# A hybrid backbone kernel: gate tiles at the end of the projection, a split q load, and statistics woven into the norm stage

## The chip, the cores and the metric

The kernel runs on one NeuronCore of a Trainium2 chip. The metric is the device time of one execution in microseconds. The engines are TensorE (PE, with its weight loads as PEld), VectorE (DVE), ScalarE (ACT), GpSimd (POOL) and SyncE (SP); each runs its own instructions in order, and they meet only at semaphores. Loads and stores are issued here from the queues of SP and ACT.

## The reference

Two layers are applied to a latent stream of 1024 tokens and a context stream of 256, both 1024 wide. Each layer normalises both streams with a modulation computed from `c` and `c_ctx`, projects them once, runs three groups of heads on the result, and joins them in one output projection with a gated residual. Cut to what matters here:

```python
def _trunk_layer(h, hc, mod, mod_c, w_in, ...):
    shift, scale, gate = jnp.split(mod[:, None, :], 3, axis=-1)
    u = _layer_norm(h) * (1.0 + scale) + shift
    uc = _layer_norm(hc) * (1.0 + scale_c) + shift_c
    z, xbc, dtr, q, k, v, gd, hp, gh = jnp.split(u @ w_in, IN_SPLITS, axis=-1)
    ...
# group A: bidirectional SSD over conv+SiLU of xbc, gated by silu(z)
# group B: differential attention: two softmax maps of q and k per head, o = (p1 - lam * p2) @ v, gated by silu(gd)
# group C: order-2 Hyena: conv of hp into v, x1, x2, two long filters applied by FFT, gated by silu(gh)
```

In the second layer the context is needed as keys and states only, so its q, gates and Hyena part are not computed there.

## The kernel before

Each layer is a chain of stages: `norm_stage`, `v_dt_stage` (values and SSD steps), `project_stage`, `attention_hyena_stage`, `ssd_stage`, a context Hyena stage in layer 0, and `output_stage`. A stage owns its semaphores and buffers; it ends with a barrier of all engines, so no load or instruction of the next stage starts before the last store of this one has landed.

`norm_stage` (line 188) reads the 10 row tiles of the streams in three batches (`batches`, line 214): two context tiles, then four and four latent tiles. DVE takes the statistics of a batch and normalises it (`statistics`, line 317), with the square root on ACT (line 300). PE multiplies the conditioning with six chunks of `w_ada` (`modulation`, `gate_step`), DVE adds the bias row to each chunk (`modulation`, line 336). After chunks 0 to 3 PE turns shift and scale onto the partitions (line 418), DVE copies them to `modT` (line 362), and the 24 items follow, eight per batch: PE turns a block of the normalised rows (`turn`), ACT writes the modulated block rounded to `u_hi` (line 290) and, for five items in eight, unrounded to `u` (line 294); DVE writes the remainder to `u_lo` (`remainders`, line 342) and for the other three items computes `u` itself (line 350). Chunks 4 and 5 are multiplied in sixteen single steps after items (`gate_after`). DVE's order is written out at lines 354 to 368. SP's order of loads (lines 263 to 282) puts the last rows `load_h(2)` ahead of chunk 4, and the bias row of chunk 3, `load_ba(3)`, behind it; at the end SP stores the gate part `mod_dram` and waits for it.

`project_stage` (line 535) goes through 52 tiles of 128 columns. The order of the tiles is the list `runs` handed over at line 2825: eight `rope` tiles (q, k), four plus eight `gate` tiles, sixteen `conv_silu`, eight `conv`, and four pairs of a `keep` gate and a `conv_gated` tile. For each tile PE runs 8 x 3 passes (`PASSES`, split operands) over up to three pieces of 512 columns. A gate tile is then one SiLU on ACT (line 831) and a store; a convolution tile is a copy on ACT (lines 840, 842), four or five DVE operations (lines 989 to 1000) and a store from ACT's queue (line 860). Between the tiles the Hyena filters are computed and transformed in chunks (16 in layer 0, 8 in layer 1): PE, DVE, ACT, POOL and SP each have such steps. `weave` (line 470) places them by a table of costs per tile and per step, in which a gate tile costs DVE nothing and a convolution 6.0 or 7.3; it is tried with four spacings between an engine's result and PE's next step, and the first that leaves no PE step after the last tile is taken (lines 558 and 559).

`attention_hyena_stage` goes through units of one head and one tile of 128 queries, latent tiles first, with Hyena steps between them. For head 0 SP loads q, the rounded k and its remainder for both maps into partitions 0 to 63, and ACT's queue the second parts into 64 to 127 (`load_scores`, line 1418). Then SP issues the first Hyena rows, waits until all of these scores' loads have landed (line 1459), and only then issues v, the gate rows, the matrices `fwd` and the second Hyena rows (lines 1461 to 1463), filter spectra, and the loads of head 1. PE starts the scores of a map when its six loads are there (line 1504). Hyena rows are turned by PE and copied by ACT (line 1653) in fixed slots (`TURN_IN`).

Of the kernel before, what the change touches and what calls it, by code (L numbers as in the profile page):

```python
# [8 lines left out]
F32 = mybir.dt.float32  # L9
# [5 lines left out]
ALU = mybir.AluOpType  # L15
# [3 lines left out]
P = 128  # L19
# [168 lines left out]
def norm_stage(nc, tag, u_hi, u_lo, ident, src_lat, src_ctx, c, c_ctx, w_ada, b_ada, mod_dram, w_in, wdt_s):  # L188
# [4 lines left out]
    with stage(nc, tag + "c_in", tag + "wada_first", tag + "wada0", tag + "wada1", tag + "wada2", tag + "bada0", tag + "bada1", tag + "cond_ready",  # L193
# [37 lines left out]

        def affine(n):
            b, k = items[n]
            side = 1 if b else 0
            return modT[:, KD + k, side:side + 1], modT[:, k, side:side + 1]

        with nc.Block() as block:
# [47 lines left out]
            def _(act):  # L285
# [12 lines left out]
                for b, t in enumerate(batches):  # L298
# [15 lines left out]
            def _(dve):  # L314
                step = 0

                def statistics(b):
                    nonlocal step
                    dve.wait_ge(h_in[b], 16)
                    for t in batches[b]:  # L320
                        for i in range(2):
                            dve.bn_stats(st[:, t, i], xn[:, t, i * BANK:(i + 1) * BANK]).then_inc(dve_step, 1)
# [6 lines left out]
                    dve.tensor_scalar(mv[:, 1, ts], mv[:, 1, ts], LN_EPS, None, ALU.add).then_inc(var_ready, 1)  # L329
                    dve.wait_ge(std_ready, b + 1)  # L330
                    dve.reciprocal(mv[:, 3, ts], mv[:, 2, ts]).then_inc(rstd_ready, 1)
                    dve.wait_ge(rstd_ready, b + 1)
                    for t in batches[b]:
                        dve.tensor_scalar(xn[:, t], xn[:, t], mv[:, 0, t:t + 1], mv[:, 3, t:t + 1], ALU.subtract, ALU.mult).then_inc(xn_ready, 1)
# [7 lines left out]
                def remainders(b):  # L342
                    for n in range(KD * b, KD * (b + 1)):
                        k = items[n][1]
                        dve.wait_ge(hi_ready, n + 1)
                        if by_act(n):
                            dve.wait_ge(u_act, acts(n) + 1)
                        else:
                            scale, shift = affine(n)
                            dve.tensor_scalar(u[:, n % 4, 0:width(b)], x_of(n), scale, shift, ALU.mult, ALU.add).then_inc(u_dve, 1)  # L350
                            dve.wait_ge(u_dve, n - acts(n) + 1)
                        dve.tensor_tensor(u_lo[:, k, cols(b)], u[:, n % 4, 0:width(b)], u_hi[:, k, cols(b)], ALU.subtract).then_inc(lo_ready, 1)
# [11 lines left out]
                remainders(0)  # L364
                remainders(1)
                modulation(4)
                remainders(2)
                modulation(5)

            @block.tensor  # L370
            def _(pe):
# [33 lines left out]
                gate_after = [n for n in range(20) if n % 5 != 4]  # L405
# [924 lines left out]
def attention_hyena_stage(nc, tag, layer, first_tile, ident, lam_vecs, qk_d, v_d, gate_d, hp_d, kf_d, fwd_d, inv_d, o_d):  # L1330
# [33 lines left out]
    with stage(nc, tag + "lam_in", tag + "s00_in", tag + "s01_in", tag + "s10_in", tag + "s11_in", tag + "v0_in", tag + "v1_in",  # L1364
# [3 lines left out]
               *(tag + "u%d_in" % c for c in range(4)), *(tag + "x%d_in" % c for c in range(4)), *(tag + "k%d_in" % c for c in range(2)), tag + "kn_in",  # L1368
# [4 lines left out]
        u_in, x_in, k_in = sems[25:29], sems[29:33], sems[33:35]  # L1373
        (kn_in, mats_in, rows_turned, rows_copied, dft_step, r_ready, x_mm, prod_step, y_ready, q_mm, q_copied, back_done, pool_step, z_step, out_ready, hy_stored) = sems[35:]
# [1491 lines left out]
```

## Time and profile before

| | us |
|---|---|
| median of 3 runs | 3764.7 |
| lowest and highest of them | 3757.56 and 3769.51 |
| profiled execution | 3763.57 |
| its span in the trace | 3761.8 |

| engine | busy us | share of the span |
|---|---|---|
| PE (matmul) | 3348.2 | 89% |
| PE weight loads, beside PE | 2728.6 | 73% |
| DVE | 2404.3 | 64% |
| ACT | 1104.9 | 29% |
| POOL | 994.6 | 26% |

The shares are means over stages with different limits. A view by stretch shows for each engine the busy time within it and the clock granted to TensorE as a share of its full 2.4 GHz (0.50 is 1.2 GHz). In a timeline each row is an instruction, or some of one kind merged, with its start, its duration, and in brackets how long the engine sat idle before it and what released it; rows of SPq and ACTq are issues of loads and stores, not the transfers.

### The profile page before, as it was taken

How to read it: one execution, taken by the hardware profiler on the slowest of the kernel's cores; microseconds unless marked ns; L12 is line 12 of the kernel's file. 1: busy time of each engine (PE TensorE's matmuls, PEld its weight loads, DVE VectorE, ACT ScalarE, POOL GpSimd, SP SyncE). 2: the span in 40 equal slices, each digit the busy share in tenths (PEclk: the TensorE clock that was granted, in tenths of full speed). 3: DMA queues.
4: the chain of work that ended last, by engine and by line, in shares of the span. 5: the costliest groups of instructions: out<-in, count | busy, mean ns of one | idle time of the engine just before them, and what ended most of it. 6: DMA issues, size and time to landing. Idle time of an engine off the chain costs nothing. (4 is left out here: it accounts for less than half of the span.)

```text
span 3761.8 us, 47984 instructions
## 1 busy us (share of the span) xinstructions
PE 3348.2 (89%) x18164; PEld 2728.6 (73%) x18164; DVE 2404.3 (64%) x3965; ACT 1104.9 (29%) x2003; POOL 994.6 (26%) x790
## 2 busy tenths in 40 slices
PE   6999999999958887996997989999999588868798
PEld 2787888888848876665783677888888488845577
DVE  4134566765448996996665324556875489969755
ACT  3112222212335555332210311222221355523321
POOL 0033334342202222211220023433343022232111
PEclk9999999999979998998998999999999799989899
DMA  5354232223171331434426155322332633133441
GB/s 204 79 158 147 82 93 90 92 85 103 57 216 43 98 102 60 161 117 154 140 79 229 54 128 171 97 87 82 108 97 75 205 93 96 43 114 114 142 147 62
DMA packets 416681, 423.57 MB, mean 113 GB/s; under 512 B 57168, under 2 KB 353104, under 8 KB 415298
## 3 DMA queue, kind: packets, MB, share of 16 engines
q1 hardware_dynamic: 369316, 314.17, 28.8%
q10 hardware_dynamic: 47136, 106.32, 8.0%
q8 instruction: 146, 2.39, 0.3%
q14 instruction: 83, 0.68, 0.1%
HBM read 287.76 MB, written 124.01 MB: 109 GB/s over the span
## 5 line engine op out<-in xcount | busy, mean ns | idle before, releaser
L778 PE MATMUL l_p_acc<-l_u_hi,l_w_hi 128*128 128x512 f32 (+1 forms) x2208 | 606.0, 376 | 29.8 <-ACT l_p_stg L842 16.1
L778 PE MATMUL l_p_acc<-l_u_hi,l_w_lo 128*128 128x512 f32 (+1 forms) x2208 | 588.3, 368 | 0.0
L778 PE MATMUL l_p_acc<-l_u_lo,l_w_hi 128*128 128x512 f32 (+1 forms) x2208 | 587.1, 367 | 0.0
L778 PEld LDWEIGHTS l_p_acc<-l_u_hi,l_w_hi 128*128 128x128 f32 x2208 | 383.7, 189 | 106.8 <-issue 33.2
L693 POOL TENSOR_TENSOR l_w_hi<-l_wt,l_p_zero 128x1024 fp32r<-128x1024 f32 x100 | 199.3, 1993 | 925.1 <-PE l_p_acc L778 758.1
L778 PEld LDWEIGHTS l_p_acc<-l_u_hi,l_w_lo 128*128 128x128 f32 x2208 | 381.2, 189 | 71.9
L778 PEld LDWEIGHTS l_p_acc<-l_u_lo,l_w_hi 128*128 128x128 f32 x2208 | 381.3, 189 | 71.7
L1512 PE MATMUL l_at_pS<-l_at_k_hi,l_at_q 128*128 128x512 f32 (+1 forms) x400 | 166.0, 415 | 125.1 <-ACT l_at_prob L1628 68.9
L1753 DVE TENSOR_REDUCE l_at_nmax<-l_at_pS 128x1 f32<-128x1280 f32 (+1 forms) x144 | 197.4, 1371 | 121.0 <-PE l_at_pS L1513 119.1
L695 POOL TENSOR_TENSOR l_w_lo<-l_wt,l_w_hi 128x1024 fp32r<-128x1024 f32 x100 | 266.4, 2664 | 7.9
L935 DVE TENSOR_TENSOR l_p_R<-l_p_sw,l_p_rs 128x512 f32<-128x512 f32 x72 | 49.7, 690 | 286.4 <-PE l_p_sw L757 286.4
L1628 ACT ACTIVATE l_at_prob<-l_at_pS,l_at_nmax 128x1280 f32<-128x1280 f32 (+1 forms) x144 | 177.2, 1231 | 126.7 <-DVE l_at_nmax L1753 126.2
L1512 PEld LDWEIGHTS l_at_pS<-l_at_k_hi,l_at_q 128*128 128x128 f32 x400 | 79.5, 199 | 163.3 <-ACT l_at_prob L1628 96.5
L2682 POOL TENSOR_TENSOR l_o_sq<-l_o_sq 128x512 f32<-128x512 f32 (+2 forms) x54 | 85.9, 1591 | 338.8 <-ACT l_o_sq L2588 336.0
L1544 PE MATMUL l_at_pO<-l_at_v,l_at_mixT 128*128 128x128 f32 x1312 | 161.3, 278 | 6.7 <-ACT l_at_mixT L1635 6.7
L1544 PEld LDWEIGHTS l_at_pO<-l_at_v,l_at_mixT 128*128 128x128 f32 x1312 | 154.3, 194 | 8.3 <-issue 4.6
L1717 POOL TENSOR_TENSOR l_at_R<-l_at_R,l_at_pt 128x256 f32<-128x256 f32 x48 | 34.9, 727 | 433.8 <-DVE l_at_pt L1792 433.8
L1635 ACT ACTIVATE l_at_mixT<-l_at_pT 128x512 f32<-128x512 f32 (+1 forms) x200 | 103.9, 520 | 140.0 <-PE l_at_pT L1528 139.9
L1513 PE MATMUL l_at_pS<-l_at_k_lo,l_at_q 128*128 128x512 f32 (+1 forms) x400 | 144.3, 368 | 0.0
L2134 POOL TENSOR_TENSOR l_sd_xend<-l_sd_tok,l_sd_mine 128x512 f32<-128x512 f32 x80 | 85.9, 1074 | 213.2 <-ACT l_sd_tok L2089 212.0
L989 DVE TENSOR_SCALAR l_p_cv<-l_p_stg,l_p_taps 128x1281 f32<-128x1281 f32 (+1 forms) x56 | 89.8, 1603 | 77.7 <-ACT l_p_stg L842 77.2
L2160 DVE SCALAR_TENSOR_TENSOR l_sd_state<-l_sd_state,l_sd_mine,l_sd_pS 128x64 f32<-128x64 f32 x576 | 116.7, 275 | 22.0 <-PE l_sd_pS L2000 21.7
(362 smaller groups left out, 7193.2 us busy)
## 6 DMA issues: line engine op xcount, KB each, us to landing
l_wt<-w_in SPq DMA_DIRECT2D x104, 512.0 KB, 3.9
l_n_wa<-w_ada SPq DMA_DIRECT2D x10, 2048.0 KB, 17.0
kf_d<-l_p_R SPq DMA_DIRECT2D x72, 256.0 KB, 3.7
xbc_d<-l_p_fin ACTq DMA_DIRECT2D x28, 640.0 KB, 3.0
l_at_K<-kf_d SPq DMA_DIRECT2D x64, 256.0 KB, 3.1
qk_d<-l_p_late ACTq DMA_DIRECT2D x12, 1280.0 KB, 4.6
l_oT<-o_d SPq DMA_DIRECT2D x10, 1024.0 KB, 6.7
l_sd_fed<-xbc_d SPq DMA_DIRECT2D x72, 128.0 KB, 2.2
```

Of the source, the lines that this page charges most:

```text
L693: pool.tensor_tensor(w_hi[m % 2][:], wt[:, m % 2], zero[:].unsqueeze(2).to_broadcast([P, KD, P]), ALU.add).then_inc(w_rounded, 1)
L695: pool.tensor_tensor(w_lo[m % 2][:], wt[:, m % 2], w_hi[m % 2][:], ALU.subtract).then_inc(w_split, 1)
L778: mm = pe.matmul(acc[:, a:a + w], (w_hi, w_lo)[wp][m % 2][:, k], (u_hi, u_lo)[up][:, k, t0 + c:t0 + c + w], start=(k == n == 0), stop=(k = ...
L989: dve.tensor_scalar(cv[:, lo:], stg[:, lo + 1:T + 2], taps[:, 1, tile:tile + 1], taps[:, 3, tile:tile + 1], ALU.mult, ALU.add).then_inc(co ...
L1512: pe.matmul(out, q_s[:, s, m, q * P:(q + 1) * P], k_hi[:, s, m, c:c + w], start=True, stop=False)
L1513: mm = pe.matmul(out, q_s[:, s, m, q * P:(q + 1) * P], k_lo[:, s, m, c:c + w], start=False, stop=True)
L1544: mm = pe.matmul(pO[:, 0:P], mixT[:, kt], v_s[:, h % 2, kt], start=(kt == 0), stop=(kt == keys(q) // P - 1))
L1628: act.activation(prob[:, (2 * n + m) % 3, 0:keys(q)], pS[:, m * T:m * T + keys(q)], ACT.Exp, bias=nmax[:, n % 2, m:m + 1], accum_out=sums[ ...
L1635: act.activation(mixT[:, 4 * b:4 * b + w // P].rearrange("p a b -> p (a b)"), pT[:, 0:w], ACT.Copy).then_inc(turned_copied, 1)
L1753: dve.tensor_reduce(nmax[:, n % 2, m:m + 1], pS[:, m * T:m * T + keys(q)], AX.X, ALU.max, negate=True).then_inc(maxed, 1)
L2134: pool.tensor_tensor(xend[:, c], x, mine[:, g % 2, 0, c].unsqueeze(3).to_broadcast([P, 2, HPG, HD]), ALU.mult).then_inc(end_scaled, 1)
L2160: last = dve.scalar_tensor_tensor(state[:, s, d, nxt, h], state[:, s, d, c, h], mine[:, s, 1, c, d, h:h + 1], pS[:, d * BANK + h * HD:d * ...
```

## The change

There are three edits. In `norm_stage`, DVE no longer takes the statistics of the last four row tiles before modulation chunk 3 but after `modT`: a half-sum follows each of the first eight remainders, the variances and the inverse follow the items 7 and 8, and a normalised tile follows each of the items 9 to 12; chunk 4 is read after those, and chunk 5 after item 20 instead of at the end. ACT's square root for that batch stands behind item 8. In the projection two of the eight z gate tiles move from before the convolutions to the very end. In attention the loads of q for head 0 bring only the 256 latent columns of the first two units; the rest of q (and in layer 0 the context's columns) is loaded by SP behind its wait for the scores' loads, and PE waits for it at the third unit.

```diff
@@ norm_stage
+        gate_after = [n for n in range(20) if n % 5 != 4]
...
+                deviation(0)
+                deviation(1)
                 act.wait_ge(modT_ready, 1)
                 for n in range(len(items)):
                     turned(n)
+                    if n == KD:
+                        deviation(2)
...
-                statistics(0)
+                rows(0)
                 modulation(0)
                 modulation(1)
-                statistics(1)
+                rows(1)
                 modulation(2)
-                statistics(2)
                 modulation(3)
                 dve.wait_ge(modT_mm, 1)
                 dve.tensor_copy(modT[:].rearrange("p a b -> p (a b)"), pT[:, 0:4 * KD]).then_inc(modT_ready, 1)
                 dve.wait_ge(modT_ready, 1)
-                remainders(0)
-                remainders(1)
-                modulation(4)
-                remainders(2)
-                modulation(5)
+                last = batches[2]
+                dve.wait_ge(h_in[2], 16)
+                for n in range(KD):
+                    remainder(n)
+                    half_sums(last[n // 2], n % 2)
+                variances(2)
+                remainder(KD)
+                inverses(2)
+                for i, t in enumerate(last):
+                    remainder(KD + 1 + i)
+                    normalise(t)
+                modulation(FRONT)
+                for n in range(KD + 1 + len(last), len(items)):
+                    remainder(n)
+                    if n == gate_after[-1] + 2:
+                        modulation(FRONT + 1)
@@ attention_hyena_stage
+        first_q = slice(CTX, CTX + 2 * P)
+        rest_q = [slice(CTX + 2 * P, T)] + ([slice(t0, CTX)] if t0 < CTX else [])
+
+        def load_rest(queue, m, part):
+
+            lo, at = AD * m, slice(AD * part, AD * (part + 1))
+            for cols in rest_q:
+                queue.dma_start(q_s[at, 0, m, cols].bitcast(F32), qk_d[part, lo:lo + AD, cols]).then_inc(q_rest_in, 16)
+
         def load_scores(queue, h, m, part):
 
             s, lo, at = h % 2, P * h + AD * m, slice(AD * part, AD * (part + 1))
-            queue.dma_start(q_s[at, s, m, t0:].bitcast(F32), qk_d[part, lo:lo + AD, t0:]).then_inc(score_in[s][m], 16)
+            cols = slice(t0, T) if h else first_q
+            queue.dma_start(q_s[at, s, m, cols].bitcast(F32), qk_d[part, lo:lo + AD, cols]).then_inc(score_in[s][m], 16)
...
                 for m in range(2):
                     sp.wait_ge(score_in[0][m], 96)
+                for m in range(2):
+                    for part in range(2):
+                        load_rest(sp, m, part)
                 load_values(0)
...
+                    if n == 2 and m == 0:
+                        pe.wait_ge(q_rest_in, 64 * len(rest_q))
@@ hybrid_backbone
-                                   ("gate", GD0, 4, t0, gate_d, None), ("gate", Z0, 8, t0, gate_z, None), ("conv_silu", XBC0, 12, 0, xbc_d, 0), ("conv_silu", XBC0 + 12 * P, 4, t0, xbc_d[1536:2048], 12),
+                                   ("gate", GD0, 4, t0, gate_d, None), ("gate", Z0, 6, t0, gate_z, None), ("conv_silu", XBC0, 12, 0, xbc_d, 0), ("conv_silu", XBC0 + 12 * P, 4, t0, xbc_d[1536:2048], 12),
...
+                                  + [("gate", Z0 + 6 * P, 2, t0, gate_z[6 * P:], None)],
```

`rows`, `half_sums`, `variances`, `inverses` and `normalise` are the pieces of the former `statistics`, with the same instructions; `remainder(n)` is one turn of the former loop in `remainders`.

## Rows read from the trace of the kernel before

**Rows 1.** Busy time by stretch: engines' busy us (instructions), PEclk, DMA share, GB/s. Projection.

```profile
169.00:1057.00 888.00, 858.10 (x4620) 736.10 (x4620) 487.00 (x583) 193.53 (x235) 298.59 (x180) 0.99 0.33 99
```

**Rows 2.** Timeline of DVE, layer 0's norm stage: start, duration, instruction, idle before.

```profile
43.06 4.84 DVE L322 BATCH_NORM_STATS2 l_n_st<-l_n_xn 128x6 f32<-128x512 f32 x8 [1.27 <-DMA l_n_xn<-x]
...
51.81 0.67 DVE L339 SCALAR_TENSOR_TENSOR l_n_mod<-l_n_pm,l_n_ba 2x512 f32<-2x512 f32 x1
...
56.27 0.96 DVE L352 TENSOR_TENSOR l_u_lo<-l_n_u,l_u_hi 128x256 fp32r<-128x256 f32 x1 [1.65 <-ACT l_n_u L294]
...
87.85 0.67 DVE L339 SCALAR_TENSOR_TENSOR l_n_mod<-l_n_pm,l_n_ba 2x512 f32<-2x512 f32 x1
```

**Rows 3.** Timelines of SP's queue and of PE, layer 0's norm stage.

```profile
31.68 7.72 SPq L253 DMA_DIRECT2D l_n_ba<-b_ada  x1
...
90.89 0.95 SPq L1043 DMA_DIRECT2D l_v_wv<-w_in  x2
...
37.88 7.03 PE L377 MATMUL l_n_pm<-l_n_wa,l_n_cond 128*2 128x512 f32 x16 [3.60 <-DMA l_n_wa<-w_ada]
```

**Rows 4.** Busy time by stretch, layer 0's norm stage, as in rows 1.

```profile
44.90:54.40 9.50, 1.87 (x18) 1.85 (x18) 7.24 (x17) 0.21 (x1) 0.00 (x0) 0.74 1.07 374
54.40:60.00 5.60, 5.60 (x12) 1.06 (x12) 2.78 (x4) 1.69 (x4) 3.45 (x2) 0.52 0.09 21
60.00:66.90 6.90, 6.90 (x25) 1.88 (x24) 3.56 (x8) 4.89 (x10) 0.00 (x0) 1.00 0.00 0
66.90:80.10 13.20, 13.20 (x57) 4.91 (x57) 9.75 (x15) 11.37 (x17) 0.00 (x0) 1.00 0.00 0
80.10:88.50 8.40, 3.43 (x22) 2.15 (x20) 6.84 (x11) 6.91 (x10) 0.00 (x0) 0.92 0.00 0
```

**Rows 5.** Timeline of DVE at the change from value stage to projection.

```profile
169.53 0.06 DVE L964 MEMSET l_p_cst<- 128x1 f32 x1 [0.89 <-PEq L167]
```

**Rows 6.** Timeline of DVE, layer 1's norm stage.

```profile
2055.38 4.84 DVE L322 BATCH_NORM_STATS2 l_n_st<-l_n_xn 128x6 f32<-128x512 f32 x8 [1.12 <-DMA l_n_xn<-h_d]
...
2064.14 0.67 DVE L339 SCALAR_TENSOR_TENSOR l_n_mod<-l_n_pm,l_n_ba 2x512 f32<-2x512 f32 x1
```

**Rows 7.** Timeline of ACT and its queue, end of layer 0's projection.

```profile
1029.25 1.24 ACT L831 ACTIVATE l_p_fin<-l_p_acc 128x1280 f32<-128x1280 f32 x1 [4.15 <-PE l_p_acc L778]
...
1045.54 0.39 ACT L840 ACTIVATE l_p_stg<-l_p_acc 128x256 f32<-128x256 f32 x1 [11.74 <-PE l_p_acc L778]
...
1052.68 0.33 ACTq L860 DMA_DIRECT2D hp_d<-l_p_fin  x1
...
1056.74 0.51 ACTq L1421 DMA_DIRECT2D l_at_q<-qk_d  x1
```

**Rows 8.** The same, end of layer 1's projection.

```profile
2918.86 1.02 ACT L842 ACTIVATE l_p_stg<-l_p_acc 128x1024 f32<-128x1024 f32 x1 [9.85 <-PE l_p_acc L778]
...
2924.67 0.33 ACTq L860 DMA_DIRECT2D hp_d<-l_p_fin  x1
```

**Rows 9.** Timeline of SP's queue: stores of the last two filter chunks, layer 0.

```profile
1025.09 0.37 SPq L632 DMA_DIRECT2D kf_d<-l_p_R  x1
...
1044.11 0.37 SPq L632 DMA_DIRECT2D kf_d<-l_p_R  x1
```

**Rows 10.** Timeline of PE: scores of the second map, both layers.

```profile
1077.10 0.80 PE L1512 MATMUL l_at_pS<-l_at_k_hi,l_at_q 128*128 128x512 f32 x1 [4.42 <-DMA l_at_k_lo<-qk_d]
...
2948.38 0.79 PE L1512 MATMUL l_at_pS<-l_at_k_hi,l_at_q 128*128 128x512 f32 x1 [4.52 <-DMA l_at_k_lo<-qk_d]
```

**Rows 11.** Busy time by stretch, start of layer 0's attention, as in rows 1.

```profile
1058.00:1077.00 19.00, 2.50 (x6) 1.82 (x6) 2.38 (x5) 1.62 (x3) 0.00 (x0) 0.50 0.90 242
1079.00:1088.00 9.00, 5.76 (x21) 4.17 (x19) 3.57 (x5) 3.13 (x5) 2.53 (x6) 0.73 1.04 392
1102.00:1112.00 10.00, 8.20 (x63) 7.29 (x62) 8.73 (x16) 6.02 (x15) 2.62 (x7) 1.00 1.02 216
```

**Rows 12.** Timeline of ACT: first copy of the second Hyena rows, layer 0.

```profile
1092.23 0.59 ACT L1653 ACTIVATE l_at_hu<-l_at_pT 128x512 f32<-128x512 f32 x1
```

More of the change, by code:

```diff
@@ L297, in _, with deviation @@
                 act.activation(cond[:], cond[:], ACT.Silu).then_inc(cond_ready, 1)
-                for b, t in enumerate(batches):
+                def deviation(b):
+                    t = batches[b]
                     act.wait_ge(var_ready, b + 1)
                     act.activation(mv[:, 2, t[0]:t[-1] + 1], mv[:, 1, t[0]:t[-1] + 1], ACT.Sqrt).then_inc(std_ready, 1)
+                deviation(0)
+                deviation(1)
                 act.wait_ge(modT_ready, 1)
@@ L315, in _, with half_sums, variances @@
                 step = 0
-                def statistics(b):
+                def half_sums(t, i):
+                    dve.bn_stats(st[:, t, i], xn[:, t, i * BANK:(i + 1) * BANK]).then_inc(dve_step, 1)
+                def variances(b):
                     nonlocal step
[L319 to L322, printed above, removed]
                     for i, t in enumerate(batches[b]):
@@ L329, in statistics, with inverses @@
                     dve.tensor_scalar(mv[:, 1, ts], mv[:, 1, ts], LN_EPS, None, ALU.add).then_inc(var_ready, 1)
+                def inverses(b):
+                    ts = slice(batches[b][0], batches[b][-1] + 1)
                     dve.wait_ge(std_ready, b + 1)
@@ L332, in statistics, with normalise, rows @@
                     dve.wait_ge(rstd_ready, b + 1)
+                def normalise(t):
+                    dve.tensor_scalar(xn[:, t], xn[:, t], mv[:, 0, t:t + 1], mv[:, 3, t:t + 1], ALU.subtract, ALU.mult).then_inc(xn_ready, 1)
+                def rows(b):
+                    dve.wait_ge(h_in[b], 16)
                     for t in batches[b]:
-                        dve.tensor_scalar(xn[:, t], xn[:, t], mv[:, 0, t:t + 1], mv[:, 3, t:t + 1], ALU.subtract, ALU.mult).then_inc(xn_ready, 1)
+                        for i in range(2):
+                            half_sums(t, i)
+                    variances(b)
+                    inverses(b)
+                    for t in batches[b]:
+                        normalise(t)
                 def modulation(j):
@@ L340, in modulation, with remainder @@
                                              1.0 if 2 <= j < 4 else 0.0, ba[:, j % 2], ALU.add, ALU.add).then_inc(mod_ready, 1)
[L342 to L352, printed above, removed]
-                statistics(0)
+                def remainder(n):
+                    b, k = items[n]
+                    dve.wait_ge(hi_ready, n + 1)
+                    if by_act(n):
+                        dve.wait_ge(u_act, acts(n) + 1)
+                    else:
+                        scale, shift = affine(n)
+                        dve.tensor_scalar(u[:, n % 4, 0:width(b)], x_of(n), scale, shift, ALU.mult, ALU.add).then_inc(u_dve, 1)
+                        dve.wait_ge(u_dve, n - acts(n) + 1)
+                    dve.tensor_tensor(u_lo[:, k, cols(b)], u[:, n % 4, 0:width(b)], u_hi[:, k, cols(b)], ALU.subtract).then_inc(lo_ready, 1)
+                rows(0)
                 modulation(0)
                 modulation(1)
-                statistics(1)
+                rows(1)
                 modulation(2)
-                statistics(2)
                 modulation(3)
@@ L403, in gate_step @@
                         mm.then_inc(mod_mm, 1)
-                gate_after = [n for n in range(20) if n % 5 != 4]
                 pe.wait_ge(cond_ready, 1)
@@ L1367, in attention_hyena_stage @@
                tag + "gated", tag + "stored0", tag + "stored1",
-               *(tag + "u%d_in" % c for c in range(4)), *(tag + "x%d_in" % c for c in range(4)), *(tag + "k%d_in" % c for c in range(2)), tag + "kn_in",
+               *(tag + "u%d_in" % c for c in range(4)), *(tag + "x%d_in" % c for c in range(4)), *(tag + "k%d_in" % c for c in range(2)), tag + "q_rest_in", tag + "kn_in",
                tag + "mats_in", tag + "rows_turned", tag + "rows_copied", tag + "dft_step", tag + "r_ready", tag + "x_mm", tag + "prod_step", tag + "y_ready",
```

4 lines of the change are left out of this document (3 added, 1 removed).

## The prediction

> **What bounds the kernel now.** I read the page first (which engine is busy, and where in the forty slices it is not), then the busy time of the long stretches, then the timeline of single engines at the three places that the change touches. In layer 0's projection TensorE is busy 858 of 888 us [rows 1]: nothing can be won inside it. What can be won lies where PE waits, and there are three such places per layer: the norm stage, the end of the projection, and the start of attention. Stages end in a barrier, so a stage that ends earlier hands the whole gain on, as long as what comes next waits for the barrier and not for data of its own.
>
> In the norm stage the turned items (PE transpose, ACT copy, DVE remainder) cannot begin before the fourth modulation chunk has been read by DVE. PE has that chunk ready at 37.88 + 7.03 = 44.9 us [rows 3], but DVE, which works in order, first takes the statistics of the last four row tiles (from 43.06) and reads the chunk at 51.81 [rows 2]. At the end of layer 0's projection PE is done when ACT starts its copy at 1045.54; four DVE operations of the convolution stand between it and the store at 1052.68, and attention's first load is issued at 1056.74 [rows 7]. Then PE waits for data: the second map's scores start at 1077.10 when the last of k_lo lands, in layer 1 at 2948.38 [rows 10], while the queues move 242 GB/s [rows 11].
>
> **Part C, the norm stage.** Modulation 3 is moved ahead of the statistics. It cannot run before 44.9; its bias row is a small load that SP issues behind the 2.1 MB of chunk 4, and no row shows when it lands, because DVE was busy. Bounds: 44.9 if it passes that load, or the end of that load. The last rows landed at 43.06 [rows 2]; chunk 4 is next in SP's order, and at 374 GB/s [rows 4] 2.1 MB take 5.6 us, so about 48.5. I take the late end: SP's own issue of that bias row took 7.72 us [rows 3], so the queue ahead of it was full. Gain at the start of the items: 51.81 - 48.5 = 3.3 us (6.9 by the early end). In layer 1 the rows land at 2055.38 and modulation 3 runs at 2064.14 [rows 6]: 2064.14 - 2055.38 - 5.6 = 3.2 us.
> The Trainium skill, "DMA: Bandwidth & Descriptors", section "Queues, rings and completion order", says that a queue's descriptors are taken in ring order on each DMA engine. By that the bias row lands behind chunk 4 (3.3 us); without it, 6.9. No row here shows its landing.
>
> The price: DVE's 51.81 - 43.06 = 8.75 us of statistics, 8.5 without two short waits for ACT, now run among the items. DVE's busy time there was 2.78 + 3.56 = 6.3 us in the first 12.5 us, 9.75 in the next 13.2, 6.84 in the last 8.4 [rows 4]. Eight half-sums (4.84 us by [rows 2]) go into the first stretch: 11.2 of 12.5. The other 3.7 go into the second: 13.4 of 13.2, so DVE, which was not the bound, becomes it. From its first remainder (56.27 before, 53.0 after) DVE has 22.9 + 8.5 = 31.4 us of work; in the first 5.6 us PE's clock is granted 0.52 [rows 4], so DVE will starve there, which I estimate at 2.5 us. It ends at 53.0 + 31.4 + 2.5 = 86.9 (84.4 if it never starves). Before, the remainders ended at 87.85 and modulation 5 followed [rows 2]. Modulation 5 now stands three remainders before the end, so the 2.4 us from 88.52 (its end) to the next stage's first load at 90.89 [rows 3], which hold its store and the barrier, shrink to the barrier; a stage change without a store shows DVE idle 0.89 [rows 5]. Next stage at 87.8 instead of 90.89: 3.1 us per layer. What waits behind the new waits: ACT's square root for the last rows stands behind item 8 and holds items 9 and on for about 1 us, covered by four buffers; PE's last eight items wait for the last normalisation, which DVE has done before item 13. Both layers: 6.3 us, bounds 4 and 12.
>
> **Part A, the projection's end.** Two of the twelve gate tiles move from before the convolutions to the end. A gate tile needs no DVE: ACT's SiLU takes 1.24 us [rows 7] and its store goes out. With the same PE end the store is issued at 1045.54 + 1.24 = 1046.8 instead of 1052.68: 5.9 us. In layer 1, 2918.86 + 1.02 = 2919.9 instead of 2924.67 [rows 8]: 4.8 us. The convolution's DVE tail now lies under two PE tiles (888 us over 52 tiles, 17 us each [rows 1]). Sum 10.7.
> The cost is in the planner that weaves the filter transforms between the tiles. In layer 0 it has nothing to spare: the last filter chunk's store is issued at 1044.11 [rows 9], inside the last tile. The change takes two DVE-free tiles from the stretch in which the large filters run, and gives them back at the end, where short chunks run. That pushes the large filters later, by my reading of the costs in the code less than one tile. The work is neither more nor less, but the last chunk can end after PE's last tile, or the planner can place PE's filter steps closer behind DVE's, so that PE waits. Bounds: nothing, or one whole chunk after the end, 1044.11 - 1025.09 = 19.0 us [rows 9] less the 5 us that the last store hides. I take 3 us, near the low end, because the planner tries four spacings until no PE step is left over. The stores are as many as before; gate rows are read two stages later.
>
> **Part B, attention's start.** In layer 0 the four q loads of head 0 shrink from 64 x 1280 to 64 x 256 words each: 1.31 MB to 0.26 MB, 1.05 MB less ahead of the second map; in layer 1, 0.79 MB less. At 242 GB/s [rows 11] that is 4.3 and 3.2 us. The rest comes back on SP's queue behind the wait for the scores' loads and ahead of v, the gate rows, the transform matrices and the second Hyena rows: 8 issues in layer 0, 4 in layer 1. Loads of this shape on SP alone move 216 GB/s [rows 11]: 4.9 and 3.7 us. Who waits: the rest of q is wanted by the third unit, two units of scores later, and is there by then. The second Hyena rows are the tight ones: 3.47 MB (v, gates, matrices, rows) at 392 GB/s [rows 11] take 8.9 us, so they landed near 1088 before; after, SP is free at 1072.8, the rest is through by about 1079.8, and they land near 1088.7. Their ACT copy at 1092.23 [rows 12] should move to 1087.9, and needs 0.6 to 1.0 us of transposes before it: a loss of some 1.6 us. Layer 0 gains 2.7 (bounds 0.5 and 4.3), layer 1, where less comes back and a quarter less is ahead of the rows, I take at all 3.2 (bounds 0.5 and 3.2). Sum 5.9.
>
> **Sum.** 6.3 + 10.7 - 3 + 5.9 = 19.9 us off the profiled execution's 3763.57, which stands within 0.03% of the median of 3764.7: 3744.
>
> **Rivals.** (1) *The given-back bytes eat the gain, and DVE eats the norm stage*: the second Hyena rows land as late as ever (0.5 us left per layer), and DVE, slowed by GpSimd's 3.45 us of weight splits beside the half-sums [rows 4], gives only 1 us per layer. Then 10.7 - 3 + 3 = 10.7 us: 3754. For it: both resources are full by the sums above. The Trainium skill, "SBUF — State Buffer", section "SBUF: two separate sides", says VectorE and GpSimd share one port pair as an exclusive lock; by it up to those 3.45 us would be lost in a layer. The 0.96 us remainder at 56.27, beside that split [rows 2], agrees.
> (2) *Slower: filter chunks left over in layer 0.* If the new plan leaves chunks after PE's last tile, each adds up to 19 us [rows 9], with PE idle. It decides from the second: two cost 38 - 5 = 33 us against 22.9 won, and the time is 3775; one costs 14 and leaves 3755. For it: the plan ended inside the last tile. Against: the planner's closer spacings, and that the last two tiles leave DVE free.
> (3) *More than the sum*: the bias row passes chunk 4, PE keeps its clock over the shorter pause, and the filters lose nothing: 12 + 10.7 + 7.5 = 30 us, 3734.
> (4) *It does not do what it says*: the wait for all of k sets the second map's start whatever q weighs, because the queues are bound by requests and not by bytes: part B is 0, the rest stays, 3750. Against it: q and k rows are alike, and the rate is steady over the stretch.
>
> **How the numbers follow.** Forecast 0.55; rival 1 0.14; rival 2 0.10 (one chunk 0.06, two or more 0.04); rival 3 0.13; rival 4 0.08. A measurement of this kernel can tell about 0.3%, 11 us, from no change. Faster by more than that, under 3753.4: forecast, rival 3, rival 4 and a little of the others, 0.79. Slower, over 3776: 0.03, with 0.18 between. The range leaves out the worst of rivals 1 and 2 and the best of 3: 3729 to 3757.
>
> **What would show it.** Right: modulation 3 near 48.5 in DVE's timeline, with PE's items starting 3 us after that; DVE without gaps from item 8 on, and the next stage's first load near 87.8; in the last projection tile an ACT SiLU and a store with no DVE work behind it, attention starting about 5.5 us after PE's end; the second map's scores 4 us earlier relative to attention's first load. Wrong: modulation 3 at 45; PE idle before filter steps, or spectra after the last tile; PE's row transposes in attention waiting for a DMA. The forecast falls if the filters are re-planned into more than 10 us of PE waits.

## The result, and the profile of the changed kernel

| | before | changed |
|---|---|---|
| median us (runs) | 3761.52 (5) | 3734.47 (5) |
| lowest and highest | 3757.56 and 3769.51 | 3733.55 and 3741.79 |
| ratio to before, 95% interval | | 0.9932, 0.9916 to 0.9948 |
| profiled execution, and its span | 3763.57, 3761.8 | 3734.47, 3732.4 |

The ratio is 25.6 us (19.6 to 31.6) off. The forecast was 19.9 us and 3744; the range (3729 to 3757) holds the median.

The first question is in which stages the time went. The length of a stage is taken here from the first issue of one stage to the first issue of the next in SP's timeline, for each profiled execution. Of before the table gives the one profiled execution and, in brackets, the mean over the kernels of the experiments that have that stage unchanged (3 to 4 executions). The same is done for the changed kernel (5 to 9). The ssd stage stands there as a stage that no edit touches.

| stage, us | before (mean) | changed (mean) | by the means | forecast |
|---|---|---|---|---|
| norm, layer 0 | 86.5 (86.1) | 82.1 (82.2) | 3.9 | 3.1 |
| norm, layer 1 | 87.3 (87.3) | 80.8 (81.1) | 6.2 | 3.1 |
| projection, layer 0 | 887.2 (883.2) | 869.7 (870.0) | 13.2 | 2.9 |
| projection, layer 1 | 747.0 (750.5) | 748.9 (748.3) | 2.2 | 4.8 |
| attention, layer 0 | 430.8 (430.0) | 429.2 (429.6) | 0.4 | 2.7 |
| attention, layer 1 | 407.4 (406.7) | 403.9 (405.1) | 1.5 | 3.2 |
| ssd, layer 0 | 222.7 | 226.7 | | |

The six stages give 27.4 us by the means, near the measured 25.6. The forecast has the right size, but two of its three parts were too small and one too large. The last row is a warning: between the two profiled executions the ssd stage grew by 4 us, and nothing in it was changed. In the 14 profiled executions of this study its length lies between 222.7 and 228.1 us. Whoever compares two executions only would look for a cause of that, and would read the 17.5 us of layer 0's projection as the edit's work, where 4 are an unlucky execution of before.

**The norm stage.** DVE's timeline of the changed kernel in layer 0 and layer 1, answering to [rows 2, 6], with GpSimd's (POOL) split of a weight tile among it:

```profile
48.55 0.68 DVE L360 SCALAR_TENSOR_TENSOR l_n_mod<-l_n_pm,l_n_ba 2x512 f32<-2x512 f32 x1 [6.51 <-DMA l_n_ba<-b_ada]
...
52.66 0.43 DVE L372 TENSOR_TENSOR l_u_lo<-l_n_u,l_u_hi 128x256 fp32r<-128x256 f32 x1 [1.65 <-ACT l_n_u L296]
...
57.83 2.42 POOL L318 TENSOR_TENSOR l_w_lo<-l_n_wa,l_w_hi 128x1024 fp32r<-128x1024 f32 x1
...
57.95 0.68 DVE L326 BATCH_NORM_STATS2 l_n_st<-l_n_xn 128x6 f32<-128x512 f32 x1
...
59.10 1.43 DVE L372 TENSOR_TENSOR l_u_lo<-l_n_u,l_u_hi 128x256 fp32r<-128x256 f32 x1
...
82.28 0.67 DVE L360 SCALAR_TENSOR_TENSOR l_n_mod<-l_n_pm,l_n_ba 2x512 f32<-2x512 f32 x1
...
84.42 1.29 DVE L372 TENSOR_TENSOR l_u_lo<-l_n_u,l_u_hi 128x512 fp32r<-128x512 f32 x2
...
2039.49 0.68 DVE L360 SCALAR_TENSOR_TENSOR l_n_mod<-l_n_pm,l_n_ba 2x512 f32<-2x512 f32 x1 [5.44 <-DMA l_n_ba<-b_ada]
...
2043.00 0.43 DVE L372 TENSOR_TENSOR l_u_lo<-l_n_u,l_u_hi 128x256 fp32r<-128x256 f32 x1 [1.40 <-ACT l_n_u L296]
```

Modulation 3 now waits for its bias row and runs at 48.55, where 48.5 was forecast. In layer 1 it runs at 2039.49, 43.9 us into the stage; there the last rows landed at 2035.1 and all of chunk 4 at 2040.6 (15.2 and 19.5 us after their issues at 2019.91 and 2021.09). The items end at 85.71 (forecast 86.9), and modulation 5 is no longer last. The next stage's first load in SP's queue [rows 3], and PE's turns of the modulation and its first gate pairs in layer 0 and layer 1:

```profile
86.53 0.95 SPq L1072 DMA_DIRECT2D l_v_wv<-w_in  x2
...
49.28 1.50 PE L447 MATMUL l_n_pT<-ident,l_n_mod 2*128 2x2 f32 x16 [4.22 <-DVE l_n_mod L360]
...
51.33 1.86 PE L431 MATMUL l_n_pm<-l_n_wa,l_n_cond 128*2 128x512 f32 x2
...
2040.23 1.15 PE L447 MATMUL l_n_pT<-ident,l_n_mod 2*128 2x2 f32 x16 [1.73 <-DVE l_n_mod L360]
...
2041.67 1.02 PE L431 MATMUL l_n_pm<-l_n_wa,l_n_cond 128*2 128x512 f32 x2
```

Busy time by stretch, with the columns of [rows 1], from the first turn on in layer 0 and in layer 1, and at attention's start in layer 0:

```profile
49.28:54.90 5.62, 5.62 (x24) 2.16 (x24) 1.67 (x4) 1.58 (x3) 0.00 (x0) 0.55 1.04 347
2040.23:2046.00 5.77, 5.77 (x31) 2.21 (x32) 3.15 (x8) 2.87 (x6) 0.00 (x0) 1.00 1.01 334
...
1052.00:1069.00 17.00, 9.09 (x27) 6.71 (x28) 8.93 (x13) 5.34 (x8) 2.53 (x6) 0.50 0.85 292
```

In layer 0 PE had paused 4.22 us before the turns, its granted clock is 0.55 of full speed in the next 5.6 us (nearly all at the 1.2 GHz level), and a pair of gate steps takes 1.86 us. In layer 1 the pause is 1.73 us, the clock stays at 1.00, and the pair takes 1.02. The pause is shorter there because PE ends chunk 3 later, 42.9 us into the stage instead of 40.6 (it takes 8.47 us at a granted clock of 0.83, against 7.03 at 1.00).

**The end of the projection.** ACT and its queue in layer 0 [rows 7]; then ACT, DVE and SP's queue in layer 1 [rows 8, 9]:

```profile
1029.99 1.24 ACT L860 ACTIVATE l_p_fin<-l_p_acc 128x1280 f32<-128x1280 f32 x1 [14.33 <-PE l_p_acc L807]
1031.26 0.33 ACTq L889 DMA_DIRECT2D gate_z<-l_p_fin  x1
...
1035.36 0.51 ACTq L1461 DMA_DIRECT2D l_at_q<-qk_d  x1
...
2892.20 1.02 ACT L860 ACTIVATE l_p_fin<-l_p_acc 128x1024 f32<-128x1024 f32 x1 [13.47 <-PE l_p_acc L807]
2893.25 0.33 ACTq L889 DMA_DIRECT2D gate_z<-l_p_fin  x1
...
2893.98 0.69 DVE L964 TENSOR_TENSOR l_p_R<-l_p_sw,l_p_rs 128x512 f32<-128x512 f32 x1 [6.55 <-PE l_p_sw L786]
...
2896.85 2.30 SPq L661 DMA_DIRECT2D kf_d<-l_p_R  x4
2899.19 0.87 SPq L662 DMA_DIRECT2D kf_d<-l_p_R  x1
...
2904.38 0.50 ACTq L1461 DMA_DIRECT2D l_at_q<-qk_d  x1
```

In layer 0 the last SiLU, the store and the barrier take 5.4 us, as forecast; before, it was 11.2 from the first copy at 1045.54 to attention's first load. In layer 1 they take 12.1 us, more than the 10.3 of before: the last filter chunk's product (DVE at 2893.98) is made from a PE step inside the very last tile, and its five stores leave at 2896.85 to 2900.1.

**Attention's start.** PE's second map of scores in both layers [rows 10], its turns of the second Hyena rows, and in layer 0 ACT's first copy of them [rows 12]; then PE's turn of them in the kernel before, layer 0:

```profile
1051.77 0.79 PE L1557 MATMUL l_at_pS<-l_at_k_hi,l_at_q 128*128 128x512 f32 x1 [2.93 <-DMA l_at_k_lo<-qk_d]
...
1068.79 1.12 PE L1600 MATMUL l_at_pT<-ident,l_at_hu 128*128 128x128 f32 x4 [3.92 <-DMA l_at_hu<-hp_d]
...
1069.94 0.60 ACT L1698 ACTIVATE l_at_hu<-l_at_pT 128x512 f32<-128x512 f32 x1 [2.09 <-PE l_at_pT L1600]
...
2920.44 0.80 PE L1557 MATMUL l_at_pS<-l_at_k_hi,l_at_q 128*128 128x512 f32 x1 [3.22 <-DMA l_at_k_lo<-qk_d]
...
2935.11 1.12 PE L1600 MATMUL l_at_pT<-ident,l_at_hu 128*128 128x128 f32 x4 [2.54 <-DMA l_at_hu<-hp_d]
```
```profile
1089.19 0.60 PE L1555 MATMUL l_at_pT<-ident,l_at_hu 128*128 128x128 f32 x4
```

Counted from the stage's first issue the second map starts at 16.4 instead of 20.4 us in layer 0 and at 16.1 instead of 19.2 in layer 1. But then PE waits 3.92 and 2.54 us for rows that in the kernel before were there when PE came to them. In layer 0 it turns them 33.5 us into the stage, later than the 32.5 of before, and ACT's first copy of them comes at 34.6 instead of 35.5: of the 4.0 us won ahead, 0.9 are left there.

### The profile page after: what moved, and what is told of

The parts are those of the page before. It is cut to its first block and busy times, and to the rows that moved or that the text cites. A ratio compares the mean times of both kernels' runs of the same rounds, so it can differ in the third digit from the quotient of the medians.

```text
span 3732.4 us, 48038 instructions
## 1 busy us (share of the span) xinstructions
PE 3343.8 (90%) x18164; PEld 2723.8 (73%) x18164; DVE 2417.6 (65%) x3965; ACT 1105.8 (30%) x2004; POOL 1004.3 (27%) x790
## 5 line engine op out<-in xcount | busy, mean ns | idle before, releaser
L1020 DVE SCALAR_TENSOR_TENSOR l_p_cv<-l_p_stg,l_p_taps,l_p_cv 128x1281 f32<-128x1281 f32 (+1 forms) x56 | 134.0, 2392 | 2.0
```

The costliest lines, as they stand in the source:

```text
L1020: dve.scalar_tensor_tensor(cv[:, lo:], stg[:, lo:T + 1], taps[:, 0, tile:tile + 1], cv[:, lo:], ALU.mult, ALU.add).then_inc(conv_step, 1)
```

## The experiments

### One part at a time

`only_c` has the new norm stage alone, `only_a` the two moved gate tiles alone, `only_b` the split q loads alone, each on the kernel before. Their diffs are the three parts of the change.

> The kernel before with the norm stage of the changed kernel and nothing else. Theory: all that the norm stage won in the changed kernel is its own, 4.4 us in layer 0 and 6.5 in layer 1, so 10.9 us off; both stages' lengths as in the changed kernel, 82.1 and 80.8 us. Rival (the sum as predicted): 3.1 us per layer, 6.3 in all, and the rest was handed over from elsewhere. If the ssd stages are as long as before (222.7 and 206.2 us), their growth by 4.0 and 1.6 us in the changed kernel has nothing to do with the norm stage.

Measured: ratio 0.9980 (0.9970 to 0.9991), 7.5 us off (3.4 to 11.3); norm stages 82.15 and 80.53 us, as in the changed kernel; ssd 225.9 and 204.5. The gain is the stage's own and is 10 us by the profile. The forecast's 6.3 is also inside the interval of the times; it is the two lengths that decide against it. Of the ssd stages one is longer and one shorter than in before (222.7 and 206.2), so the run doesn't tie their growth to the norm stage.

> The kernel before with two gate tiles moved to the end of the projection and nothing else. Theory: the new weave alone wins 17.5 us in layer 0's projection (5.8 at its end, the rest from waits of PE that the new order avoids) and loses 1.9 in layer 1 (the last filter chunk now ends behind the last gate tile): 15.6 us off. Rival: the waits of PE inside layer 0's projection vary from run to run and the order wins 5.8 there and 0 in layer 1: 6 us off.

Measured: 0.9960 (0.9947 to 0.9972), 15.1 us off (10.5 to 19.9); projections 870.8 and 747.8. The gain in layer 0 is there without the other parts, so it isn't drift of a single execution.

> The kernel before with the split q loads and nothing else. Theory: the second map's scores start 4 us earlier in each layer, but PE then waits 3.9 and 2.5 us for the second Hyena rows, so the attention stages are 1.6 and 3.5 us shorter: 5.1 us off. Rival (the price per byte only): 2.7 and 3.2, 5.9 off. The two differ by where PE waits, not by the time.

Measured: 0.9995 (0.9985 to 1.0006), 1.9 us off (2.3 slower to 5.6 faster); attention 428.3 and 404.3. PE waits 4.96 and 2.65 us for the second Hyena rows. The time alone can't tell the two readings apart. The waits can, and they are those of the changed kernel.

### Where layer 0's projection won 13 us

```diff
-    woven = [weave(costs, n_rope, chunks, NP, handover) for handover in (3.0, 2.5, 2.0, 1.0)]
+    woven = [weave(costs, n_rope, chunks, NP, handover) for handover in ((2.0, 1.0) if len(filters) > 1 else (3.0, 2.5, 2.0, 1.0))]
```

> The kernel before; only the filter planner of layer 0 takes the spacing 2.0 instead of 2.5, which is the one that the changed kernel's order ends up with. Theory A: the closer spacing by itself avoids PE's two waits of 5 us behind DVE in layer 0's projection: 5 to 10 us off. Theory B: it is the order of the tiles, which puts one more tile between those DVE steps and the PE step that needs them; then this is within 3 us of the kernel before, or slower because PE's steps stand closer behind DVE's.

Measured: 0.9972 (0.9960 to 0.9984), 10.5 us off (6.0 to 15.0), with the order of the tiles unchanged; layer 0's projection 878.0, 5.2 less than the mean before. What the time shows beyond that is not placed: no other stage was edited. PE's waits in layer 0's projection (total, times, longest), of before and of this kernel:

```profile
PE l_p_sw L756 <- DVEq L928: 9.9, 2, 5.2
PE l_p_acc L778 <- ACT l_p_stg L842: 6.2, 3, 2.5
...
PE l_p_sw L737 <- DVE l_p_R L935: 1.8, 2, 0.9
```
```profile
PE l_p_sw L756 <- DVEq L928: 4.3, 2, 3.7
PE l_p_acc L778 <- ACT l_p_stg L842: 2.6, 3, 2.0
PE l_p_sw L737 <- DVE l_p_R L935: 0.9, 1, 0.9
```

Theory A holds. In all three executions with spacing 2.5 and the old order, PE's waits behind DVE's filter steps come to 9.7 to 9.9 us; with spacing 2.0 they come to 4.2 to 4.5, whatever the order of the tiles. The wait that goes is one of 5.17 us at 879.35. The rows around it, SP, DVE and PE, of before and of the changed kernel:

```profile
857.02 0.17 DVE L948 MEMSET l_p_R<- 1x128 f32 x1
...
865.11 0.38 SPq L641 DMA_DIRECT2D l_wt<-w_in  x1
865.53 3.12 SPq L632 DMA_DIRECT2D kf_d<-l_p_R  x4
...
874.21 0.42 DVE L1177 TENSOR_TENSOR l_p_R<-l_p_eo 128x256 f32<-128x256 f32 x1 [6.06 <-DMA kf_d<-l_p_R]
...
879.35 0.77 PE L756 MATMUL l_p_sw<-l_p_R,l_p_late 128*128 128x128 f32 x2 [5.17 <-DVEq L928]
```
```profile
846.69 0.17 DVE L977 MEMSET l_p_R<- 1x128 f32 x1
...
846.88 2.30 SPq L661 DMA_DIRECT2D kf_d<-l_p_R  x4
...
852.31 0.43 DVE L1206 TENSOR_TENSOR l_p_R<-l_p_eo 128x256 f32<-128x256 f32 x1 [5.45 <-DMA kf_d<-l_p_R]
...
859.43 0.39 PE L785 MATMUL l_p_sw<-l_p_R,l_p_late 128*128 128x128 f32 x2
```

DVE may not overwrite the products before the store of the chunk before has landed, and it waits for that in both kernels (6.06 and 5.45 us). The difference is when the store leaves. In before DVE has written the last product at 857.2 (the memset), but SP issues the stores only at 865.53, 8.3 us later: the plan put a weight tile's load in front of them, and that load waits until GpSimd has split an earlier tile (to 865.08). With spacing 2.0 no load stands in between, the stores leave at 846.88, as soon as DVE is done, and DVE is through with its next step at 855.1, 4.3 us before PE needs it. PE's own distance did not grow: it comes to the step 18.6 us after its filter step before (855.55 to 874.2), and 18.5 us in the changed kernel (840.97 to 859.43). The plan counts a fixed 5 us for a store from its start, and nothing for a load that waits ahead of it. This is read from the rows; no run moved a store alone.

The wait on ACT's copies (6.2 us in before) sits in rope tiles that no edit touches. It is 0.2 us or less in only_c and only_b, which have the same tiles and the same plan, and 0 to 4.8 us in the others: 2.1 in the mean over the three executions with the old plan, 2.2 over the nine with the new one. So it is scatter, a part of the 17.5 us between two executions but not of the 13 between the means. Of those the rows account for 5.8 at the end, 5.5 for the wait above (9.8 against 4.3 in the mean) and 0.9 for a second one.

```diff
-    woven = [weave(costs, n_rope, chunks, NP, handover) for handover in (3.0, 2.5, 2.0, 1.0)]
+    woven = [weave(costs, n_rope, chunks, NP, handover) for handover in ((2.5,) if len(filters) > 1 else (3.0, 2.5, 2.0, 1.0))]
```

This run, as all that follow, starts from the changed kernel.

> The changed kernel; layer 0's filter planner is held at the spacing 2.5 of the kernel before, which leaves the last filter chunk's final PE step, its DVE steps and its store behind the last gate tile. It is the forecast's second rival made real, with one chunk left. By that rival's price (19 us a chunk less 5 that the store hides) it is 14 us slower than the changed kernel. Other theory: only the last step of the chunk is left, not a whole chunk, so the end of layer 0's projection grows by some 4 to 8 us, as layer 1's did (12.1 instead of 5.3 us), and the DVE wait of 5 us that the spacing 2.5 had before may come back: 5 to 12 us slower.

Measured: 0.9957 (0.9945 to 0.9969), against 0.9932 of the changed kernel: 9.4 us slower than it, still faster than before. Layer 0's projection is 881.5 us. From the last SiLU to attention it takes 13.3 us instead of 5.3, and PE's waits behind DVE are 9.8 us again instead of 4.2: 8.0 + 5.6, less 2.8 of scatter in the waits on ACT's copies, while the stage is 11.8 longer than in the changed kernel's profile. What is left over is the last step of a chunk, not a chunk; my rival's 14 us was too dear, though its mechanism is real.

### The end of layer 1's projection

```diff
-    woven = [weave(costs, n_rope, chunks, NP, handover) for handover in (3.0, 2.5, 2.0, 1.0)]
+    woven = [weave(costs, n_rope, chunks, NP, handover) for handover in (2.5, 2.0, 1.0)]
```

> The changed kernel; the filter planner starts its list of spacings at 2.5 instead of 3.0. Layer 0 still ends up at 2.0, layer 1 takes 2.5 and has its last filter step of PE in tile 47 instead of 51. Theory: the end of layer 1's projection, 12.2 us from the last SiLU to attention's first load, shrinks to 5.4 as in layer 0: 6.7 us off the changed kernel, some 36 off the kernel before. Rival: the closer spacing makes PE wait for DVE inside the projection and gives back the 6.7.

Measured: 0.9930 (0.9907 to 0.9953), no different from the changed kernel. The rival holds. The end shrank from 12.15 to 5.95 us, and one wait of PE came instead:

```profile
2410.60 0.37 SPq L670 DMA_DIRECT2D l_wt<-w_in  x1
2411.01 3.00 SPq L661 DMA_DIRECT2D kf_d<-l_p_R  x4
...
2418.18 1.04 DVE L1210 TENSOR_TENSOR l_p_R<-l_p_Tm 128x512 f32<-128x512 f32 x1 [11.84 <-DMA kf_d<-l_p_R]
...
2429.83 0.77 PE L785 MATMUL l_p_sw<-l_p_R,l_p_late 128*128 128x128 f32 x2 [6.19 <-DVEq L957]
```

It is the mechanism of the section above, again with a store: SP issues the chunk's stores at 2411.01 behind the load of a later weight tile, which waits for GpSimd's split to end at 2410.57, though DVE wrote the last of them at 2402; DVE waits 11.84 us for them and PE 6.19 us for DVE.

Three more runs have the two edits of the next section in common and differ in the list of spacings alone: the old one, then (4.0, 2.0, 1.0), then (2.75, 2.0, 1.0).

> The changed kernel with the bias row ahead of chunk 4 and the rest of q behind the second Hyena rows, and the planner as it was. By the two single runs the norm stages win 1 to 2.6 us each and the attention stages 1 to 2.5 each over the changed kernel: 5 to 9 us off it, about 0.991 of the kernel before. If all three together (0.9906) owed something to the spacings, this is slower than that.

> As the run before, and the planner's list of spacings is 4.0, 2.0, 1.0: layer 0 still ends up at 2.0, layer 1 takes 4.0, by which its last filter step of PE stands in tile 49 instead of 51 and PE's steps stand further from DVE's. Theory: the end of layer 1's projection shrinks from 12.1 to about 5.4 us without the 6.6 us wait of PE that the spacing 2.5 brought: 6 us less than the run before. Rival: a wait on the store of an earlier chunk turns up with this plan too and gives it back.

> As the run before, with the list 2.75, 2.0, 1.0: layer 1 takes 2.75 and has its last filter step of PE in tile 47. Theory: the end of layer 1's projection is 5.4 to 6 us as with 2.5; whether PE waits 6 us inside for DVE, which waits for a store of the chunk before, depends on where the planner puts that one step. If it does, this is no faster than the run with the old list; if not, 6 us faster.

| | ratio to before (95%) | layer 1's projection | its end | PE waits behind DVE's filter steps |
|---|---|---|---|---|
| bias_and_rest (3.0) | 0.9913 (0.9894 to 0.9933) | 749.3 | 12.1 | 1.2 |
| wide_spacing (4.0) | 0.9924 (0.9904 to 0.9944) | 757.9 | 6.0 | 11.9 |
| spacing_275 (2.75) | 0.9883 (0.9864 to 0.9902) | 744.2 | 6.0 | 1.4 |

PE's waits in layer 1's projection, of the second and of the third kernel:

```profile
PE l_p_sw L786 <- DVEq L958: 11.9, 5, 5.2
PE l_p_acc L808 <- ACT l_p_stg L872: 11.6, 6, 5.5
```
```profile
PE l_p_acc L808 <- ACT l_p_stg L872: 11.2, 6, 5.3
...
PE l_p_sw L786 <- DVEq L958: 1.4, 1, 1.4
```

bias_and_rest is 7 us under the changed kernel, as expected, and no different from all_three below (0.9906), so the spacings had given nothing there. wide_spacing is no faster than it: its rival holds, since the end is 6.1 us shorter and the waits are 10.7 longer. A wider spacing does not mean fewer waits: 4.0 has five of them, and DVE waits three times 5.3 to 6.6 us for stores that SP issued behind a weight load (at 2402.14, 2540.30 and 2810.26). Only 2.75 ends early and has none to speak of, and it has the best time of all kernels here: 3715.69 us against the changed kernel's 3734.47, with intervals of the ratio that don't meet (0.9864 to 0.9902, 0.9916 to 0.9948). All plans do the same work. Against bias_and_rest, which differs by the list alone, it is 11 us faster by the ratio, but the intervals just overlap; the stage is 5.1 us shorter, of which the end gives 6.1. That length alone would not show it, for rest_late below, with the old list, has 743.8 in one execution.

### The bias row and the rest of q

```diff
-                for j in range(FRONT, NCH):
-                    load_wada(j)
-                    load_ba(j - 1)
+                load_ba(FRONT - 1)
+                load_wada(FRONT)
+                load_wada(FRONT + 1)
+                load_ba(FRONT)
```

> The changed kernel; the bias row of modulation chunk 3 is issued ahead of chunk 4 instead of behind it. Theory: modulation 3 in layer 0 runs at 45 instead of 48.55 us, PE's pause ahead of the turns falls from 4.2 to under 1 us, its clock stays up, so the gate pairs take 1.02 us from the first one on (1.86 twice and 1.25 in the changed kernel), and the next stage starts 4 to 5 us earlier; in layer 1 some 1 us: 5 to 6 us off the changed kernel. Rival: DVE is the bound from the first remainder on and gains only what it starts earlier, or the later chunk 4 delays the gate steps: under 2 us.

Measured: 0.9900 (0.9878 to 0.9923); norm stages 81.3 and 79.3 us. PE and DVE in layer 0:

```profile
37.70 9.88 PE L408 MATMUL l_n_pm<-l_n_wa,l_n_cond 128*2 128x512 f32 x16 [3.32 <-DMA l_n_wa<-w_ada]
48.42 1.15 PE L448 MATMUL l_n_pT<-ident,l_n_mod 2*128 2x2 f32 x16 [0.84 <-DVE l_n_mod L361]
...
47.68 0.68 DVE L361 SCALAR_TENSOR_TENSOR l_n_mod<-l_n_pm,l_n_ba 2x512 f32<-2x512 f32 x1 [5.97 <-PE l_n_pm L408]
```

Modulation 3 is no longer released by the load but by PE, 0.1 us after chunk 3 ends, and PE's pause is 0.84 us. In all_three and bias_and_rest, which have this edit too and whose chunk 3 took 7.03 us, it runs at 45.01 and 45.07. So the row's place in SP's queue is what set 48.55 in the changed kernel. By the ratio this is 12.0 us under the changed kernel, but the intervals overlap, and the stages give less. Of the gain I was only half right: here chunk 3 itself took 9.88 us instead of 7.03, at a granted clock of 0.71 of full speed, and from 49.5 to 54.0 us, over the first two pairs, it was 0.62. Over the five executions with this edit layer 0's stage is 77.9 to 81.3 us (79.7 in the mean, 2.5 less than in the changed kernel) and the shortest is the one whose pairs all took 1.02 us; layer 1's is 79.3 to 79.6 (1.8 less; 1.3 if early_filters is left out, whose chunk 3 also took 9.96 us). From the first remainder to the last DVE needs 31.3 us where all pairs were short (spacing_275) and 34.5 where one of 1.86 us came between (all_three): an earlier start helps DVE only as far as PE's clock lets it be fed.

```diff
-                for m in range(2):
-                    for part in range(2):
-                        load_rest(sp, m, part)
                 load_values(0)
                 sp.dma_start(fwd[:], fwd_d).then_inc(mats_in, 16)
                 sp.dma_start(flat(u, 1), chunk_rows(1)).then_inc(u_in[1], 16)
+                for m in range(2):
+                    for part in range(2):
+                        load_rest(sp, m, part)
```

> The changed kernel; the rest of q is issued behind the second Hyena rows instead of ahead of v. Theory: PE's waits for the second Hyena rows (3.9 and 2.5 us) go away, the third unit's q is there in time, and the attention stages are 3.5 and 2.2 us shorter: 5.7 us off the changed kernel. Rival: the rows' copy or the softmax sets the pace next (under 2 us), or the third unit now waits for its q.

Measured: 0.9912 (0.9893 to 0.9931), 7.5 us under the changed kernel, with intervals that overlap; attention 427.5 and 403.7. PE's two turns of the second Hyena rows:

```profile
1069.99 0.92 PE L1600 MATMUL l_at_pT<-ident,l_at_hu 128*128 128x128 f32 x4
...
1073.68 1.12 PE L1600 MATMUL l_at_pT<-ident,l_at_hu 128*128 128x128 f32 x4 [2.76 <-ACT l_at_hu L1698]
```

The first starts without a wait, the second waits for ACT as in the kernel before, and the third unit doesn't wait for its q. Over five executions with this edit attention is 426.3 and 402.9 us in the mean, 3.4 and 2.2 less than with the rest of q ahead. So the bytes that come back had eaten part B, and where they stand in the queue decides it.

> The changed kernel with all three: spacings from 2.5 on, bias row ahead of chunk 4, rest of q behind the second Hyena rows. They stand in different stages, so by the theories of the single runs their gains add: 17 to 18 us off the changed kernel, about 0.988 of the kernel before. By the rivals 0 to 4 us off.

Measured: 0.9906 (0.9888 to 0.9924), 9.8 us under the changed kernel instead of 17 to 18. Layer 1's projection is 753.0 us, with its end at 6.0 and PE's waits behind DVE at 6.6: the spacing gave nothing. The other two edits gave 2.6 and 3.5 us in layer 0 and 1.2 and 2.2 in layer 1.

## Why the prediction was right, and where it was not

**Part C, forecast 6.3, measured 10.** The start was right: modulation 3 at 48.55 (forecast 48.5), by the place of the bias row behind chunk 4. The rule of the Trainium skill, "DMA: Bandwidth & Descriptors", section "Queues, rings and completion order", is that descriptors are taken in ring order on each DMA engine. That landing and bias_first agree with it. The price was right in kind: DVE has next to no gap from 58 us on and PE waits for it (1.1 us before the last eight items). In layer 0 it ended 1.2 us earlier than forecast, and the next stage's first load follows the last remainder by 0.8 us (forecast 0.9). In layer 1 modulation 3 ran 43.9 us into the stage, where 39.9 + 5.6 = 45.5 was reckoned. The step that failed is the late bound, "the end of that load". Chunk 4 was sized rightly (it landed 5.5 us behind the rows, at 2040.6), but the bias row's wait had ended at 2039.49, 1.1 us before all of chunk 4 was there. The same rule allows it: it orders each DMA engine's share, not whole loads. PE's pause was 1.73 us and the clock did not fall, which saved 0.7 us in the turns (1.15 instead of 1.86) and 0.84 + 0.26 in the first two pairs (1.02 each; 1.86 and 1.28 in before). I had charged the slow clock to both layers alike.

Rival 1's second half, DVE losing to GpSimd, took 1.2 us in layer 0 and 2.0 in layer 1, not 3.45, and in before DVE had already lost 1.2 and 0.5 there (in layer 0 the remainders at 56.27 and 58.65 took 0.96 and 1.08 us). The rows show it: beside GpSimd's split a remainder takes 1.43 us instead of 0.43 (59.10), while a half-sum takes 0.68 as always (57.95). The Trainium skill, "SBUF — State Buffer", section "SBUF: two separate sides", puts VectorE and GpSimd under one exclusive lock, and counts under it, on VectorE's side, operations in a 2-port mode, and those with two SBUF inputs beside a GpSimd operation that reads SBUF. Both rows agree with that: the remainder reads two SBUF tiles, the half-sum one. The rival had put the loss on the half-sums.

**Part A, forecast 10.7 - 3 = 7.7, measured 15.4 by the stages.** The 5.9 us at layer 0's end were right (5.8). The step that failed is the price of the new plan: "Bounds: nothing, or one whole chunk after the end". I bounded it from below at nothing, and it was a gain of 5.5 us: the trace of before showed two waits of PE behind DVE's filter steps, 9.9 us together, and I did not ask what held them or what another plan would do to them. A plan that is made anew can win as well as lose, and the rows that show what it now wastes are the bound on the good side.

The 4.8 us of layer 1 were wrong. I asked only of layer 0 whether the filters would end in time. In layer 1 the new order put the last chunk into the last tile, and the end went from 10.3 to 12.1 us. It is rival 2's mechanism in the layer that I had not looked at. That layer 1's projection is still 2.2 us shorter in the mean is within its scatter (747 to 754 before, 744 to 750 after), and I cannot say more of it.

**Part B, forecast 5.9, measured 1.9.** The bytes ahead of the second map were right, 4.0 and 3.1 us (forecast 4.3 and 3.2). The loss was mis-sized: I reckoned the rest of q at 216 GB/s and what follows at 392, which puts the rows 32.0 us behind the stage's start and ACT's copy at 32.8; PE turned them at 33.5 and ACT copied them at 34.6, and from 1052 to 1069 us the queues moved 292 GB/s over all. Layer 1, to which I gave no loss, waits 2.54 us. That is the first half of rival 1, and rest_late shows that it is a matter of order.

**The sum.** By the stages 7.5 us too small: 3.8 and 7.7 too little in C and A, 4.0 too much in B. The time is the one that rival 3 gave (3734), but not in its way: A won more than rival 3 allowed, and B less than the forecast. That the forecast came within 6 us of the measured gain is in part luck: 11.5 us too little in two parts and 4.0 too much in the third offset each other. Two of the signs that it named for being wrong did come: PE's turns in attention wait for a DMA, and in layer 1 the last chunk's stores leave after the last tile.

## What to carry to other kernels

Where a planner lays out the work, a small edit of its input lays out all of it anew: price the waits that the present plan has as well as those that a new one may bring, in every layer that uses it, and try several plans on the chip. A store that another engine waits for leaves when its turn in the queue comes, not when its data are ready: look for loads ahead of it that wait for a buffer. A load that is moved behind a critical one comes back ahead of something else, so ask what is next in its queue. Compare stages over several executions of the same code before giving an edit a few microseconds.

## What had not been expected of the hardware

The same code scatters by stage more than the whole does: the untouched ssd stage of layer 0 took 222.7 to 228.1 us in 14 executions (2.4%, where 17 executions of the kernel before lie within 0.6%), and PE's waits for ACT's copies in layer 1's untouched rope tiles 6.0 to 12.9 us.

PE's pause ahead of the turns does not decide its clock alone. In all 13 cases with a pause of 2.5 us or more the first pair took 1.86 us, and in the four with 1.6 to 2.0 us, all in layer 1, the first pairs took 1.02. A pause of 0.84 us left the clock at its upper level in layer 1 in all five executions with the bias row in front, but in layer 0 one or two of the first three pairs took 1.2 to 1.9 us in four of five, and in layer 1 of early_filters two did. What else decides the clock there stayed open.
